# Input projection of a hybrid encoder: where the ada blocks, the bias skew copy, the first conv tap and the weight splits run

## The edit

- The skew copy is issued by GpSimd at the start of the SSM diagonal stage.
- VectorE does all ada blocks from block 8 on. The pooling units get two each, the convolution units eight in all (pattern 1, 1, 0), the gate units two each as before.
- In every unit ScalarE splits the high part before it evacuates, and VectorE splits the low part before anything else; before, both came after. In the convolution units VectorE does its ada block behind the taps.
- The first convolution tap and the bias are one ScalarE activation; the SiLU of a unit comes after the first tap of the next.
- The loops of the convolution and gate units are unrolled; the first two weight tiles of the output projection are loaded three units ahead like the others; the constants share a semaphore.

```diff
@@ -54,9 +54,9 @@
 U_END = 209
 
 
-ADA_START, ADA_XS, ADA_Z, ADA_END = 8, 20, 32, 48
+ADA_START, ADA_XS, ADA_Z, ADA_END = 8, 24, 32, 48
 ADA_PE, ADA_POOL, ADA_DVE = (0, 1, 4), (2, 6), (3, 5, 7)
-ADA_IN_U = (1, 1, 1, 2, 2, 2, 2, 1)
+ADA_IN_XS = (1, 1, 0, 1, 1, 0, 1, 1, 0, 1, 1, 0)
 
 
 def build(nc, io, out):
...
@@ -396,23 +397,18 @@
 
         def ada_owner(b):
 
-            nv, npl = len(ADA_DVE), len(ADA_POOL)
+            if b in ADA_POOL:
+                return s_adaP, ADA_POOL.index(b) + 1
             if b < ADA_START:
-                if b in ADA_POOL:
-                    return s_adaP, ADA_POOL.index(b) + 1
                 return s_adaV, ADA_DVE.index(b) + 1
-            if b < ADA_XS:
-                return s_adaV, nv + b - ADA_START + 1
-            if b < ADA_Z:
-                return s_adaP, npl + b - ADA_XS + 1
-            return s_adaV, nv + ADA_XS - ADA_START + b - ADA_Z + 1
-
-        def ada_src(eng, b, i=0, per=0):
+            return s_adaV, len(ADA_DVE) + b - ADA_START + 1
+
+        def ada_src(eng, b):
 
             if b < ADA_START:
                 eng.wait_ge(s_adaF[b // 2], 16)
                 return ada_w0[:, b // 2, :, (b % 2) * 256:(b % 2) * 256 + 256]
-            eng.wait_ge(s_adaL[b % 2], 16 * ((b - ADA_START) // 2 + 1) + 8 * per * i)
+            eng.wait_ge(s_adaL[b % 2], 16 * ((b - ADA_START) // 2 + 1))
             return ada_w[:, b % 2]
 
         def ada_dve(dve, b):
...
@@ -444,22 +440,20 @@
             if b == ADA_POOL[0]:
                 pool.wait_ge(s_addV, KT - 1)
             if b >= 2:
-                pool.wait_ge(s_red, b - 1 + per * i)
+                pool.wait_ge(s_red, b - 1)
             pool.tensor_tensor(ada_r[b % 2][:], w[:, 0], w[:, 1], ALU.add).then_inc(s_adaP, 1)
 
-        def ada_pe(pe, b, i=0, per=0):
-
-            owner, n = ada_owner(b + per)
-            pe.wait_ge(owner, n - per + per * i)
+        def ada_pe(pe, b):
+
+            pe.wait_ge(*ada_owner(b))
             for m in range(2):
-                last = pe.matmul(pM[:, 1, ds(512 + 2 * b + m + per * 2 * i, 1)], ada_r[b % 2][:, m * P:(m + 1) * P],
+                last = pe.matmul(pM[:, 1, 512 + 2 * b + m:513 + 2 * b + m], ada_r[b % 2][:, m * P:(m + 1) * P],
                                  ones[:, 0:1], start=True, stop=True)
             last.then_inc(s_red, 1)
 
-        def ada_load(sp, b, i=0, per=0):
+        def ada_load(sp, b):
             if b >= ADA_START + 2:
-                owner, n = ada_owner(b - 2)
-                sp.wait_ge(owner, n + per * i)
+                sp.wait_ge(*ada_owner(b - 2))
             l, c = divmod(b * 256, 6 * D)
             sp.dma_start(ada_w[:, b % 2], unit_src(io["w_ada"][l], 0, 8, c, 256)).then_inc(s_adaL[b % 2], 16)
 
...
@@ -484,10 +478,10 @@
             if u < U_U:
                 return []
             if u < U_XS:
-                b = ADA_START + sum(ADA_IN_U[:u - U_U])
-                return list(range(b, b + ADA_IN_U[u - U_U]))
+                return [ADA_START + 2 * (u - U_U), ADA_START + 2 * (u - U_U) + 1]
             if u < U_Z:
-                return [ADA_XS + u - U_XS]
+                b = ADA_XS + sum(ADA_IN_XS[:u - U_XS])
+                return list(range(b, b + ADA_IN_XS[u - U_XS]))
             return [ADA_Z + 2 * (u - U_Z), ADA_Z + 2 * (u - U_Z) + 1]
 
         block = ctx.enter_context(nc.Block())
...
@@ -534,8 +528,10 @@
             sp.wait_ge(s_nlV, KT - LO_POOL)
             sp.wait_ge(s_nlP, LO_POOL)
             for u in range(0, U_OUTB):
-                if 3 <= u + 3 < U_OUTB:
+                if u + 3 < U_OUTB:
                     load_unit(sp, u + 3, 0, unit_src(w_in, 0, 8, in_cols(u + 3), P))
+                elif u + 3 < U_OUTB + 2:
+                    load_unit(sp, u + 3, 0, unit_src(w_out, 8, 8, (u + 3 - U_OUTB) * P, P))
                 for b in ada_of(u + 1) if u + 1 < U_OUTB else ():
                     ada_load(sp, b)
             stream_rest(sp)
...
@@ -717,9 +712,9 @@
                 pe.wait_ge(s_evin[q % 2], q // 2 + i)
 
         def inproj_pe(pe):
-            def unit(u, i=0, hook=None):
-                pe.wait_ge(s_lo, u + 1 + 2 * i)
-                ev_in_wait(pe, u, i)
+            def unit(u, hook=None):
+                pe.wait_ge(s_lo, u + 1)
+                ev_in_wait(pe, u)
                 gemm_tile(pe, u, pG[:, u % 2], rh=Hh, rl=Hl, k_wait=hook).then_inc(s_used, 1)
 
             def pool_product(n):
...
@@ -751,20 +746,8 @@
                     pool_product((u - 3) // 2)
             pool_product(3)
 
-            for s in range(2):
-                unit(U_XS + s, hook=sums_of(U_XS + s - 1))
-            with pe.Fori(1, 6) as i:
-                for s in range(2):
-                    unit(U_XS + s, i, lambda k: ada_pe(pe, ADA_XS - 1 + s, i, 2) if k == 4 else None)
-            for s in range(2):
-                unit(U_Z + s, hook=sums_of(U_Z + s - 1))
-            with pe.Fori(1, 4) as i:
-                for s in range(2):
-                    def hook(k):
-                        if k == 4:
-                            for n in range(2):
-                                ada_pe(pe, ADA_Z - 2 + 2 * s + n, i, 4)
-                    unit(U_Z + s, i, hook)
+            for u in range(U_XS, U_OUTB):
+                unit(u, hook=sums_of(u - 1))
             for b in ada_of(U_OUTB - 1):
                 ada_pe(pe, b)
 
...
@@ -786,34 +769,43 @@
             for j in range(8):
                 u = U_U + j
                 act.wait_ge(s_used, u + 1)
+                split_hi(act, u + 2)
                 if j >= 2:
                     act.wait_ge(s_pg, j - 1)
                 act.activation(up[:, j % 2, 8:8 + SEQ], pG[:, u % 2], ACT.Copy).then_inc(s_evin[u % 2], 1)
-                split_hi(act, u + 2)
                 if u >= 3 and u % 2 == 1:
                     for q in range(4):
                         yp_evac(4 * ((u - 3) // 2) + q)
             for q in range(4):
                 yp_evac(12 + q)
-            with act.Fori(0, 6) as i:
-                for s in range(2):
-                    u = U_XS + s
-                    act.wait_ge(s_used, u + 1 + 2 * i)
-
-
-                    act.activation(cp[:, s, 2:2 + SEQ], pG[:, u % 2], ACT.Copy).then_inc(s_evin[u % 2], 1)
-                    split_hi(act, u + 2, i)
-                    act.wait_ge(s_conv, s + 1 + 2 * i)
-                    act.activation(xbc[:, ds(2 * i + s, 1), :], ca[:, s:s + 1, :], ACT.Silu).then_inc(s_silu, 1)
-            act.wait_ge(s_conv, 12)
+
+            def silu(j):
+                act.wait_ge(s_conv, j + 1)
+                act.activation(xbc[:, j], ca[:, j % 2], ACT.Silu).then_inc(s_silu, 1)
+            for j in range(12):
+                u, s = U_XS + j, j % 2
+                act.wait_ge(s_used, u + 1)
+                split_hi(act, u + 2)
+                act.activation(cp[:, s, 2:2 + SEQ], pG[:, u % 2], ACT.Copy).then_inc(s_evin[u % 2], 1)
+                act.wait_ge(s_evin[u % 2], u // 2 + 1)
+                if j >= 2:
+                    act.wait_ge(s_silu, j - 1)
+                else:
+                    act.wait_ge(s_yps[s], 64)
+                act.activation(ca[:, s], cp[:, s, 0:SEQ], ACT.Identity, bias=par[:, 2, P_CB + j:P_CB + j + 1],
+                               scale=par[:, 1, P_CW + j:P_CW + j + 1]).then_inc(s_tap, 1)
+                if j:
+                    silu(j - 1)
             for j in range(8):
                 u = U_Z + j
                 s = j % 2
                 act.wait_ge(s_used, u + 1)
+                split_hi(act, u + 2)
+                if j == 0:
+                    silu(11)
                 if j >= 2:
                     act.wait_ge(s_zs[s], 16 * (j // 2))
                 act.activation(cp[:, s, 0:SEQ], pG[:, u % 2], ACT.Silu).then_inc(s_evin[u % 2], 1)
-                split_hi(act, u + 2)
 
         def inproj_dve(dve):
             for s in range(2):
...
@@ -830,6 +822,7 @@
                 u, s, g = U_U + j, j % 2, 3 - j // 2
                 adds += g + 1
                 w = (ta, tb)[g % 2]
+                split_lo(dve, u + 2)
                 for b in ada_of(u):
                     ada_dve(dve, b)
                 dve.wait_ge(s_win, adds)
...
@@ -842,28 +835,21 @@
                     dve.wait_ge(s_ypm, 4 * (j // 2))
                 dve.scalar_tensor_tensor(pg[:, s], w[:, s, 8:8 + SEQ], 1.0 / POOL_WINDOWS[g],
                                          up[:, s, 8:8 + SEQ], ALU.mult, ALU.subtract).then_inc(s_pg, 1)
+            for j in range(12):
+                u, s = U_XS + j, j % 2
                 split_lo(dve, u + 2)
-            dve.wait_ge(s_yps[0], 64)
-            dve.wait_ge(s_yps[1], 64)
-            with dve.Fori(0, 6) as i:
-                for s in range(2):
-                    u = U_XS + s
-                    dve.wait_ge(s_evin[u % 2], u // 2 + 1 + i)
-                    for k in range(5):
-                        w = par[:, 1, ds(P_CW + k * 12 + s + 2 * i, 1)]
-                        o, x_ = ca[:, s], cp[:, s, k:k + SEQ]
```

(46 more changed lines are left out.)

## The program it belongs to

```python
cs = jax.nn.silu(c)
for i in range(DEPTH):                                   # DEPTH = 2
    mod = (cs @ w_ada[i] + b_ada[i])[:, None, :]         # w_ada[i]: 1024 x 6144
    shift1, scale1, gate1, shift2, scale2, gate2 = jnp.split(mod, 6, axis=-1)
    hm = rmsnorm(x, norm_g[i, 0]) * (1.0 + scale1) + shift1
    ...
# even_mixer, layer 0
proj = h @ w_in
z, xbc, dt_raw, u = jnp.split(proj, [...])               # 1024, 1536, 32, 1024 columns
xbc = jax.nn.silu(dwconv(xbc, conv_w, conv_b))           # depthwise, 5 taps along the sequence
pg = multiscale_pool(u)                                  # windows 2, 4, 8, 16
yp = jnp.einsum('bsgc,gcd->bsgd', pg, pool_w) * pool_scale
# odd_mixer, layer 1: the relative-position bias, read from a skewed copy in DRAM
bias = rel_table[t5_bucket(kpos[None, :] - qpos[:, None])]
```

## Where the time went without the edit

| what | value |
| --- | --- |
| time, median of 3 runs | 3386.08 us (3385.67 to 3387.14) |
| profiled execution | 3381.23 us, span 3379.4 us |
| PE, DVE, ACT, POOL busy | 90%, 51%, 30%, 13% of the span |
| mean granted TensorE clock | 0.918 |
| high part of one weight tile (ACT) | 1.05 us |
| low part of one weight tile (DVE) | 1.22 us, up to 4.63 us in the convolution units |
| skew copy, 7680 KB, issue to landing | 45.3 us |

### Its profile

How to read it: one execution, slowest core, us unless ns; L and a number is a source line. 1 busy time by engine, 2 the same in 40 slices (tenths; PEclk the granted TensorE clock), 3 DMA queues, 4 the chain that set the end, 5 groups by cost and what they waited for, 6 DMA issues and landing times.

```text
span 3379.4 us, 35015 instructions
## 1 busy us (share of the span) xinstructions
PE 3034.7 (90%) x14024; PEld 2463.7 (73%) x14024; DVE 1712.7 (51%) x1882; ACT 1025.2 (30%) x1483; POOL 431.5 (13%) x247
## 2 busy tenths in 40 slices
PE   6698898897696999999995999999895999999996
PEld 5467686674475888888874788887675888888885
DVE  7367872356437333333336576776736433333335
ACT  3122312450213121222123456556623211211212
POOL 3326700126302000000002000000002000000000
PEclk7899898858797999999996999999896999999998
DMA  5563383100210111111111111111220111111111
GB/s 187 187 195 93 106 263 134 52 1 1 99 50 13 51 49 50 50 46 47 50 44 62 49 44 44 37 44 42 77 84 17 44 50 50 43 50 50 50 50 50
DMA packets 262121, 228.24 MB, mean 68 GB/s; under 512 B 6717, under 2 KB 242718, under 8 KB 261982
## 3 DMA queue, kind: packets, MB, share of 16 engines
q1 hardware_dynamic: 250038, 178.27, 17.1%
q0 software_dynamic: 11984, 48.61, 3.8%
HBM read 202.02 MB, written 32.70 MB: 69 GB/s over the span
## 4 chain that ended last, share of the span: by engine, by line
PE 64%; DVE 6%; ACT 2%; issue 2%; POOL 2%; DMA 1%; POOLq 0%; DVEq 0%; ACTq 0%
PE psum_gemm L203 10%; PE psum_gemm L207 10%; PE psum_gemm L204 10%; PE psum_gemm L1578 7%; PE psum_misc L203 6%; PE psum_misc L204 6%; PE psum_misc L207 6%; PE psum_misc L1609 2%; PE psum_gemm L1630 2%; PE psum_gemm L1618 2%; DVE mix_out L285 1%; DVE x_res L319 1%; POOL y_S L1287 1%; PE psum_misc L269 1%; PE psum_misc L256 1%
## 5 line engine op out<-in xcount | busy, mean ns | idle before, releaser
L203 PE MATMUL psum_gemm<-h_hi,w_hi 128*128 128x512 f32 x2128 | 845.7, 397 | 76.3 <-POOL h_lo L346 38.6
L204 PE MATMUL psum_gemm<-h_lo,w_hi 128*128 128x512 f32 x2128 | 837.6, 394 | 0.0
L207 PE MATMUL psum_gemm<-h_hi,w_lo 128*128 128x512 f32 x2128 | 662.1, 393 | 0.0
L203 PEld LDWEIGHTS psum_gemm<-h_hi,w_hi 128*128 128x128 f32 x2128 | 405.9, 191 | 169.2 <-issue 70.5
L204 PEld LDWEIGHTS psum_gemm<-h_lo,w_hi 128*128 128x128 f32 x2128 | 405.6, 191 | 84.3 <-issue 1.0
L207 PEld LDWEIGHTS psum_gemm<-h_hi,w_lo 128*128 128x128 f32 x2128 | 404.2, 190 | 85.8
L1430 ACT ACTIVATE w_hi<-w_raw 128x1024 fp32r<-128x1024 f32 x130 | 137.6, 1058 | 608.5 <-PE psum_misc L207 401.7
L203 PE MATMUL psum_misc<-ffn_act_hi,w_hi 128*128 128x512 f32 x704 | 276.1, 392 | 9.3 <-DVE ffn_act_lo L1475 4.7
L204 PE MATMUL psum_misc<-ffn_act_lo,w_hi 128*128 128x512 f32 x704 | 275.1, 391 | 0.0
L1486 DVE TENSOR_TENSOR mix_out<-mix_out,psum_misc 128x1024 f32<-128x1024 f32 x96 | 117.1, 1220 | 290.7 <-PE psum_misc L207 290.7
L330 POOL TENSOR_TENSOR x_res<-x_res,mix_out 128x1024 f32<-128x1024 f32 x12 | 28.2, 2347 | 1714.4 <-DVE mix_out L285 1714.4
(11 more groups left out here) (285 smaller groups left out, 4750.5 us busy)
## 6 DMA issues: line engine op xcount, KB each, us to landing
w_raw<-in_f_w_up SPq DMA_DIRECT2D x88, 512.0 KB, 3.8
ada_w<-in_w_ada SPq DMA_DIRECT2D x40, 1024.0 KB, 6.7
w_raw<-in_f_w_down SPq DMA_DIRECT2D x44, 512.0 KB, 3.4
w_raw<-in_e_w_in SPq DMA_DIRECT2D x29, 512.0 KB, 4.6
w_raw<-in_o_w_qkv SPq DMA_DIRECT2D x24, 512.0 KB, 3.9
ada_w_first<-in_w_ada SPq DMA_DIRECT2D x4, 2048.0 KB, 19.4
w_raw<-in_e_w_out SPq DMA_DIRECT2D x16, 512.0 KB, 3.7
skew_scratch<-bias_scratch POOLq DMA_DIRECT2D x1, 7680.0 KB, 45.3
```

What stands on the lines that cost most here:

```text
L203: pe.matmul(o, wh, rh[:, k, c], start=(k == 0), stop=False)
L204: pe.matmul(o, wh, rl[:, k, c], start=False, stop=False)
L207: last = pe.matmul(o, wl, rh[:, k, c], start=False, stop=(k == nk - 1))
```

## Timing with the edit

Slower: a run takes 3.9% more time than it did.

The changed kernel took 3519.27 us (median of 4 runs, 3517.32 to 3522.83) where the kernel before took 3386.61 us beside it: a ratio of 1.0387 (95% interval 1.0368 to 1.0406), so 3.9% slower, some 133 us. The forecast was 3478 us, at most 3505: the direction came, the size was too small.

The account below looks back on a forecast made before the run. The input projection was taken as bound by TensorE, which waits for VectorE when it stands still. 51 + 80 + 29 + 7 - 30 - 34 = 103 us slower, less some 10 us, gave 3478 us, between 3440 and 3505.

Parts of the forecast that it names:

- gate units: two blocks ready 10.3 us after the unit's end, read at 5.0: Gate units: late ada sums cost a 5.3 us stall and 2 us of clock, seven times, 51 us.
- convolution units: new waits of 80, old waits and clock of 34 gone: Convolution units: sums ready at 13.1 us, 8 us stall plus 2 us clock, eight times, 80 us; 34 us of old loss gone.
- pooling units: long stall of 30 gone, 29 of new waits, 7 at the last pool product: Pooling units: 30 us gained; 7 us on four units, 29 us lost; last pool product waits 7 us longer.
- taken off for slow taps and sums taken sooner: Whole sum: some 10 us off, as taps were read with GpSimd busy and some sums may be taken sooner.
- the 2 us taken for each stall: Input projection: each TensorE stall costs some 2 us more through the lower granted clock.
- the old loss in the convolution units: Convolution units before the change: TensorE stands 21.6 us and the 0.91 clock costs another 14 us; 34 us counted as gain.
- the price of an ada block in the pooling units: VectorE's ada sums, about 4.0 us a block; in pooling units the resulting 7 us falls on four units, 29 us.
- one long stall: Input projection: TensorE stands 28.3 us for the first ada sums, weights late beside the skew copy; removal gains 30 us.

## Review

### Why the forecast had the direction right and the size too small

**The main cause.** The changed kernel is slower because VectorE does the ada blocks of a unit behind the weight split, in the convolution units behind the taps too, and these can start only when TensorE has ended the unit, since the low part is made from ScalarE's high part, and the high part goes into the buffer that the unit frees. TensorE reads the sums 5 us after that end, in the middle of the next unit. So it waits in almost every unit, 136.9 us in all, and runs at the lower clock after most of these waits. With the blocks put back to the head of VectorE's turn and nothing else altered, the kernel took 3340.17 us instead of 3519.27 (beside kernels before of 3389.88 and 3386.61 us), and the wait fell to 8.5 us. With the split order alone put into the pooling and gate units of the kernel before, that one took 3481.25 us instead of 3389.88. More ada work on VectorE is not the cause: in the fastest of these kernels VectorE has it all. The forecast named this cause. It also means that the rest of the change is a gain: with the blocks first it is some 50 us faster than the kernel before, most of it in the convolution units (123.7 us instead of 159.2 for eleven). Which of its parts gives that was not tried.

**Point by point.** The forecast was a sum over stages; the trace gives each from evacuation to evacuation. The last column adds up to 139.3 us, which is how far the two profiled executions lie apart; the medians are 133 us apart.

| step of the forecast | forecast, us | measured, us |
| --- | --- | --- |
| gate units: two blocks ready 10.3 us after the unit's end, read at 5.0 | +51 | +48.5 (142.9 instead of 94.4) |
| convolution units: new waits of 80, old waits and clock of 34 gone | +46 | +42.7 (202.0 instead of 159.3) |
| pooling units: long stall of 30 gone, 29 of new waits, 7 at the last pool product | +6 | +36.9 (205.4 instead of 168.5, units 1 to 9) |
| taken off for slow taps and sums taken sooner | -10 | -5.8: the gate and convolution stages came out 2.5 and 3.3 us below |
| up to the end of unit 0, and start of the output projection | 0 | +3.7 and +3.7 |
| all that follows | 0 | +3.8, within the scatter of the six traces (5.8 us) |

**The gate and convolution units were right**, in mechanism and size. The taps took 5.25 us without GpSimd instead of the 5.8 us read before, the first tap 1.24 us; the waits were 7.2 us instead of 8 in a convolution unit, 4.3 us instead of 5.3 in a gate unit. The clock cost more than the 2 us taken for each stall: in the gate units busy time grew by 18.6 us over seven to eight stalls, about 2.5 us each. The two errors largely cancel, which is luck: the sizes are better than the terms they were made of. One term was added up wrongly and did no harm: the old loss in the convolution units was told as 21.6 us of standing and 14 us of clock, but the 34 us that went into the sum leave 12 for the clock.

**The step that failed is the price of an ada block in the pooling units.** It was taken as 4.0 us, read from a gate unit, where GpSimd does no arithmetic. In the pooling units the change puts the block exactly beside GpSimd's window sums: both start when the unit has ended. There the first block took 10.7 us in the units with four window sums (8.18 us for six of its steps) and less in those with fewer, so TensorE waited 10.7 us in each of units 2 and 3, and in six units rather than four. When GpSimd was made to wait until the blocks were done, TensorE waited in four units, 4.3 us each, its idle time in units 2 to 9 was 32.0 us instead of 53.8, and the kernel took about 24 us less; the forecast's own count, 4 x 5.3 us and 11.6 us at the last pool product (4.6 us as before and 7 more), is 32.8 us. Units 1 to 9 then took 180.7 us instead of 205.4: the overlap with GpSimd is 24.7 us of the 30.9 us by which this stage went past its forecast. The other 6 us were not taken apart; 1 us of them comes from measuring at ScalarE's evacuation, which now stands behind its split.

The trace of the kernel before had the price. Most plainly behind unit 3, where VectorE's ada block met three window sums, and six of its steps took 7.90 us:

```profile
157.35 7.90 DVE L430 SCALAR_TENSOR_TENSOR ada_w<-ada_w,silu_c 128x256 f32<-128x256 f32 x6
...
157.40 1.92 POOL L898 TENSOR_TENSOR pool_a<-pool_in 128x1039 f32<-128x1039 f32 x1 [3.01 <-ACT pool_in L791]
```

The low part of a weight tile, too, took up to 4.63 us in the convolution units beside GpSimd and 1.22 us elsewhere. Of all this the forecast used only that the taps would get cheaper.

The Trainium skill, page "SBUF — State Buffer", section "Who interferes with whom", states that a VectorE instruction with two SBUF inputs contends with a GpSimd instruction that reads SBUF. The trace agrees: six steps with two tensor inputs each took 8.18 us instead of 3.09 while window sums of 1.9 to 2.4 us ran, and took their usual time when the sums had ended. The step ahead of them, with one tensor input, was slow too: 2.01 us instead of 0.35.

**The copy.** The kernel before had one long stall: TensorE waited 28.3 us for the first ada sums, whose weights landed late beside the skew copy. The forecast had it worth 30 us. With the copy moved to the SSM diagonal stage and nothing else altered, the gain was some 18 us (3371.12 instead of 3389.88 us): unit 2 ended 30.8 us sooner, and 8.7 us were lost in unit 3 to the same overlap of an ada block with window sums (9.79 us for six steps). The stall had kept the two engines apart. Where the copy runs now no cost is seen: from the first evacuation of the output projection to the last decay activation of the diagonal stage, with the copy in between, it takes 221.3 us in the kernel before, 221.3 us with the copy moved alone and 221.4 us in the changed kernel. From the same point to the end the kernel before took 2833.8 us and the kernels with the copy moved 2834.0 to 2839.5 us; with the copy moved alone the further 5 us arise more than 300 us behind that point, long after the copy has landed.

**The small ends.** The start of the output projection takes 35.2 us instead of 31.5 in every kernel with the split ahead of the blocks in the gate units, and 31.2 us with the blocks first. That the last sums, which come later there, hold back the end of the stage fits this; it was not tried by itself. The 3.7 us up to the end of unit 0 are scatter between executions: the kernel with the later window sums does the same work up to there and was at 91.3 us, the changed kernel at 95.7 and the kernel before at 92.0.

### What to carry to other kernels

- When a piece of work is moved behind another in an engine's queue, ask what the one in front waits for. Work whose operands are ready early belongs ahead of the first wait for the present tile; behind it, it is as late as that tile, and whoever reads it in the next tile stalls. Here that order alone was worth 179 us.
- Take the price of a moved instruction from a stretch where the same neighbours are busy as at its new place. The same block cost 3.9 us and 10.7 us in one kernel, by what GpSimd did beside it.
- Parts of a change are to be measured apart. Here the moved copy was a gain, hidden under the loss from the order.

### What was not expected of the hardware

- Small VectorE steps beside long GpSimd sums pay much more than their share. In the pooling units of the changed kernel the first seven steps of a block took 10.2, 8.2, 6.7 and 5.1 us beside four, three, two and one window sums, and 3.4 us without: some 1.6 to 1.7 us for each sum. The sums took 1.9 to 2.4 us each, as without VectorE to within 0.13 us. Beside a longer VectorE instruction that isn't so: in the kernel with the blocks at the head of the turn the low part of a weight tile (2.94 us there instead of 1.22) and a sum of 1.9 us ran together, and the sum took 2.78 us.
- TensorE stood from about 112 to 124.5 us in the second pooling unit of the changed kernel but for two small sums. The granted clock was 1.00 until 116 us and 0.50, the lower of its two levels (1.2 GHz), from 118 us, and it stayed there for about 5.5 us after TensorE was busy again. The windows at its end:

```profile
125.00:127.00 2.00, 2.00 (x6) 1.52 (x6) 0.01 (x1) 0.00 (x0) 0.00 (x0) 0.50 0.95 314
...
129.00:131.00 2.00, 2.00 (x8) 1.61 (x7) 0.00 (x0) 0.00 (x0) 0.00 (x0) 0.76 0.46 112
131.00:133.00 2.00, 2.00 (x10) 1.64 (x9) 0.00 (x0) 0.09 (x1) 0.00 (x0) 1.00 0.00 0
```
